# Diffusion trunk on eight cores: key and value tiles begun per scale piece, token squares on ScalarE, later maxima inside attention, fewer modulation pieces in the first FFN

## What was changed

- Modulation and tiles: the scale pieces are awaited one by one. After each, two of the eight contraction slices of the scaled weights are made, and TensorE does these slices of tiles 0 to 3. For the context tiles the tokens are scaled instead of the weights. The loads are in another order (weights and tokens ahead of the pieces), with 7 buffers for the pieces instead of 4.
- Squares: the tokens are loaded a second time, as rows (`xn`, ten loads of 0.5 MB), and ScalarE squares and sums them by its accumulator. The squares on TensorE and their transposition are gone.
- Evictions: values of latent tokens leave PSUM by ScalarE; their bias is added behind the attention. The last multiplication of the keys' norm and the copies for the second score product move to GpSimd. Query norms are computed once for all four groups instead of per group.
- Maxima: only those of the first pair of key heads are taken ahead of the attention, 1024 keys at a time and the last 256 apart. Those of the second pair are 26 chunks inside the first ten steps of the attention. The maxima reach the operand by a copy from PSUM and not by a DMA.
- Modulation pieces: 11 on TensorE, 16 in the attention, 17 in FFN 0, 4 in FFN 1 (before 8, 18, 22, 0).

```diff
 EARLY = 2 * D // AU
-NR = NU - EARLY
+LATE = 3
+NPE = EARLY + LATE
+NR = NU - NPE
 WINDOWS = (2, 4, 8, 16)
...
-        EU = [4, 5, 6, 7, 0, 1, 2, 3]
-        ATT_ROWS = 18
+        EU = [4, 5, 6, 7, 0, 1, 2, 3] + list(range(EARLY, NPE))
+        ATT_HALVES = [1] * 9 + [3] + [2] * 10
+        ATT_ROWS = sum(ATT_HALVES) // 2
+        FFN0_ROWS = range(2, 2 + NR - NG - ATT_ROWS)
         NMX = NKV * 5
         MAXW = [P] * 4 + [NQ - 4 * P]
+        CHUNKS = [(j, b, c, 1) for j in (2, 3) for b in range(5) for c in range(2)] + [(j, b, 2, 2 if b < 4 else 1) for j in (2, 3) for b in (0, 2, 4)]
+        NCH = len(CHUNKS)
...
+            def token_rows(t):
+                if t >= 2:
+                    sp.wait_ge(xsq_ready, t - 1)
+                sp.dma_start(xn[t % 2][:, :], xn_d[:, t * D:(t + 1) * D]).then_inc(xn_in[t % 2], 16)
...
                 sp.dma_start(slot[g % NS][:, :], ffn_d[g]).then_inc(ffn_in[g % NS], 16)
 
             sp.dma_start(cst[:, :], cst_d[:, :]).then_inc(cst_in, 16)
-            for i in range(4):
-                early(i)
             sp.dma_start(wkv[:, :, :], wkv_d[:, :, :]).then_inc(wkv_in, 16)
             tokens(0)
+            early(0)
+            early(1)
             tokens(1)
-            for i in range(4, 8):
-                early(i)
+            early(2)
+            early(3)
+            early(4)
+            token_rows(0)
+            token_rows(1)
+            early(5)
+            early(6)
+            early(7)
             tokens(2)
             tokens(3)
+            token_rows(2)
+            token_rows(3)
...
+            sp.dma_start(grow[:, :, :], tab_d[:, 2 * LT * HD:].rearrange("p (z d) -> p z d", z=2)).then_inc(tab_in, 16)
+            sp.dma_start(own[:, :], own_d[:, :]).then_inc(tab_in, 16)
+            token_rows(4)
+            token_rows(5)
+            sp.wait_ge(rows_ps, 8)
+            sp.dma_start(wq[:, :, :], wq_d[:, :, :]).then_inc(wq_in, 16)
+            token_rows(6)
+            token_rows(7)
             tokens(4)
...
+            token_rows(8)
+            token_rows(9)
+            sp.wait_ge(kq_ps, 4)
+            sp.dma_start(adl[0][:, :, :], ada_d[EARLY]).then_inc(ada_in[1], 16)
+            sp.wait_ge(kv_done, 8)
+            sp.dma_start(adl[2][:, :, :], ada_d[EARLY + 2]).then_inc(ada_in[3], 16)
...
-                if g >= 5 and r < NR:
+                if g >= 5 and r < NR - NG:
                     rows(r)
                     r += 1
...
+                if NI + NS + 1 <= g < NI + NS + 1 + NG:
+                    if g == NI + NS + 1:
+                        sp.wait_ge(pl_ps, FT)
+                        sp.wait_ge(nss_ready, 3)
+                    rows(g - (NI + NS + 1) + NR - NG)
...
+                k = krc[b % 2][:, :, :].rearrange("p i (h d) -> p (i h) d", d=HD)
+                pool.tensor_tensor(k, k, kn1[b % 2][:, :].unsqueeze(2).broadcast_to([P, 2 * NKV, HD]), ALU.mult).then_inc(krn_ready, 1)
...
+            def squares(t):
+                act.wait_ge(xn_in[t % 2], 16 * (t // 2 + 1))
+                act.activation(xn[t % 2][:, :], xn[t % 2][:, :], ACT.Square, scale=float(D) ** -0.5, accum_out=rt[:, t:t + 1]).then_inc(xsq_ready, 1)
...
+            def high_weights(k0, k1):
+                if k0 == 0:
+                    act.wait_ge(wkv_in, 16)
+                act.wait_ge(gain_ready, k0 + 2)
+                for k in range(k0, k1):
+                    act.activation(wkh[:, k, :], wkv[:, k, :], ACT.Copy, scale=nA[:, 0, k:k + 1]).then_inc(wkh_ready, 1)
+
+            def values(t):
+                act.wait_ge(kv_done, t + 1)
+                act.wait_ge(r_ready, t // 2 + 1)
+                act.wait_ge(kraw_ready, t + 1)
+                act.activation(vt[:, t, :], ps[:, TILE_BANK[t], AU:2 * AU], ACT.Copy, scale=rt[:, t:t + 1]).then_inc(v_free, 1)
...
+                    c = slice(z * HQ, (z + 1) * HQ)
+                    act.activation(oT[:, jp, c], oT[:, jp, c], ACT.Identity, bias=vb[:, jp:jp + 1]).then_inc(o_ready, 1)
 
             for s in range(2 * KT):
                 for a in range(2):
@@ -603,9 +699,15 @@
...
-            for k in range(FT):
-                dve.tensor_scalar(wc[:, k, :], wkv[:, k, :], nA[:, 1, k:k + 1], None, ALU.mult).then_inc(wc_ready, 1)
-            for k in range(FT):
-                dve.wait_ge(wkh_ready, k + 1)
-                dve.scalar_tensor_tensor(wkl[:, k, :], wkv[:, k, :], nA[:, 0, k:k + 1], wkh[:, k, :].bitcast(fp32), ALU.mult, ALU.subtract).then_inc(wkl_ready, 1)
...
+            def scales(e):
+                f = slice(FT + 2 * e, FT + 2 * e + 2)
+                k = slice(2 * e, 2 * e + 2)
+                dve.wait_ge(mod_sum, e + 1)
+                both = mod_cols(FT + 2 * e, FT + 2 * e + 2)
+                ab = cst[:, C_AB + FT + 2 * e:C_AB + FT + 2 * e + 2]
+                step(dve.tensor_tensor(modc[:, k], both[:, :, 1], ab, ALU.add))
+                link(dve.tensor_tensor(mod[:, f], both[:, :, 0], ab, ALU.add))
+                nw = cst[:, C_NW + 2 * e:C_NW + 2 * e + 2]
+                dve.scalar_tensor_tensor(nA[:, 0, k], mod[:, f], 1.0, nw, ALU.add, ALU.mult).then_inc(gain_ready, 1)
+                dve.scalar_tensor_tensor(nA[:, 1, k], modc[:, k], 1.0, nw, ALU.add, ALU.mult).then_inc(gain_ready, 1)
+                if e == 0:
+                    dve.wait_ge(x_in[0], 16)
+                dve.wait_ge(gain_ready, 2 * e + 2)
+                for m in range(2 * e, 2 * e + 2):
+                    dve.tensor_scalar(xr[0][:, m, :], xr[0][:, m, :], nA[:, 1, m:m + 1], None, ALU.mult).then_inc(xc_ready, 1)
+
+            def low_weights(e):
+                for m in range(2 * e, 2 * e + 2):
+                    dve.wait_ge(wkh_ready, m + 1)
+                    dve.scalar_tensor_tensor(wkl[:, m, :], wkv[:, m, :], nA[:, 0, m:m + 1], wkh[:, m, :].bitcast(fp32), ALU.mult, ALU.subtract).then_inc(wkl_ready, 1)
...
             def key_sums(b):
...
+            def maxima(m):
+                b = m % 5
+                dve.wait_ge(mx_ps, m + 1)
+                dve.reduce_max(mx[0:MAXW[b], 0, m:m + 1], wide(MX_BANK[m % 2], 2)[0:MAXW[b], :], axis=AX.X).then_inc(mx_red, 1)
+
             query_rest(0)
+            maxima(0)
+            query_rest(1)
+            keys(8)
+            maxima(1)
+            keys(9)
+            key_rope(4)
+            maxima(2)
             key_sums(4)
-            query_rest(1)
+            maxima(3)
...
+            def negated(jp, last):
+                v = slice(10 * jp, 10 * (jp + 1))
+                for e in last:
+                    link(dve.tensor_tensor(mx[:, 0, v], mx[:, 0, v], mx[:, e, v], ALU.max))
+                dve.tensor_scalar(mneg[:, v], mx[:, 0, v], -1.0, None, ALU.mult).then_inc(mneg_ready, 1)
+
+            for j in range(2):
+                dve.wait_ge(mf_ps, j + 1)
+                dve.reduce_max(mx[:, 1, 5 * j:5 * j + 4], wide(MX_BANK[j], 2).rearrange("p (b n) -> p b n", n=XW), axis=AX.X).then_inc(mf_red, 1)
+            dve.wait_ge(mf_ps, 3)
+            dve.reduce_max(mx[0:MAXW[4], 1, 4:10:5], ps[0:MAXW[4], TR_BANK[4], :].rearrange("p (j n) -> p j n", n=XW), axis=AX.X).then_inc(mf_red, 1)
+            dve.wait_ge(mf_red, 3)
+            negated(0, (1,))
...
+            def row_half(h):
+                r, e = divmod(h, 2)
+                u = NPE + r
+                if e == 0:
+                    dve.wait_ge(adr_in[r % NA], 16 * (r // NA + 1))
                 if r == 0:
                     dve.wait_ge(crow_ready, 2)
-                w = adr[r % NA]
-                step(dve.scalar_tensor_tensor(w[:, 0, :], w[:, 0, :], 1.0, crow[:, :], ALU.mult, ALU.mult, accum_out=mraw[:, 2 * u:2 * u + 1]))
-                dve.scalar_tensor_tensor(w[:, 1, :], w[:, 1, :], 1.0, crow[:, :], ALU.mult, ALU.mult, accum_out=mraw[:, 2 * u + 1:2 * u + 2]).then_inc(row_sum, 1)
+                w = adr_of(r)
+                inst = dve.scalar_tensor_tensor(w[:, e, :], w[:, e, :], 1.0, crow[:, :], ALU.mult, ALU.mult, accum_out=mraw[:, 2 * u + e:2 * u + e + 1])
+                if e:
+                    inst.then_inc(row_sum, 1)
+                else:
+                    step(inst)
+
+            def key_chunk(i):
+                j, b, c, m = CHUNKS[i]
+                u = 5 * j + b
+                dve.wait_ge(mc_ps, i + 1)
+                src = ps[0:MAXW[b], COL, :]
+                if c < 2:
+                    dve.reduce_max(mx[0:MAXW[b], c * 2, u:u + 1], src, axis=AX.X).then_inc(mc_red, 1)
+                else:
+                    dve.reduce_max(mx[0:MAXW[b], 1, u:u + m], src[:, 0:m * XW].rearrange("p (b n) -> p b n", n=XW), axis=AX.X).then_inc(mc_red, 1)
...
+                if s == 2 * KT - 3:
+                    columns_taken(2 * NPE, 5 * FT)
                     gain_of(2, 1, mod[:, 4 * FT:5 * FT]).then_inc(modB_ready, 1)
-                if 1 <= s <= ATT_ROWS:
-                    row_unit(done)
-                    done += 1
+                for e in range(3):
+                    if chunk < NCH and s < KT:
```

(211 more changed lines are left out.)

674 lines of the change are left out of this document (349 added, 325 removed).

## What the kernel has to compute

```python
for i in range(2):                      # layer 0 mixes by attention, layer 1 by pooling
    sh1, sc1, g1, sh2, sc2, g2 = split(silu(c) @ ada_w[i] + ada_b[i], 6)       # latent tokens
    csh1, csc1, ... = the same from c_ctx                                      # context tokens
    hx = rmsnorm(x, norm_w[i, 0]) * (1 + sc1) + sh1
    hc = rmsnorm(xc, norm_w[i, 0]) * (1 + csc1) + csh1
    if i == 0:
        q, k, v = hx @ wqkv             # 16 query heads, 4 key and value heads, 64 wide
        k, v = [hc @ wkv, k], [.., v]   # 256 context and 1024 latent tokens in one softmax
        q, k = rmsnorm per head, then rope for the latent ones
        dx = softmax(q @ k.T / 8) @ v @ wo
    else:
        dx = pool_mixer(hx)             # centred windows of 2, 4, 8, 16, then a grouped matmul
    x = x + g1 * dx
    h = rmsnorm(x, norm_w[i, 1]) * (1 + sc2) + sh2
    x = x + g2 * (silu(gate) * val) @ w_down     # gate, val = depthwise conv of h @ w_up, width 3
return rmsnorm(x, final_norm)           # D = 1024, hidden 2816, all float32
```

## The kernel as it stood

| what | before |
|---|---|
| time, median of 3 runs | 625.9 us (625.14 to 626.26) |
| the profiled execution | 623.47 us, span of its slowest core (core 0) 621.7 us |
| spans of the 8 cores | 621.7, 617.6, 606.6, 601.6, 608.7, 602.6, 604.6, 608.2 us |
| their mean granted TensorE clock | 0.843, 0.841, 0.928, 0.925, 0.918, 0.926, 0.886, 0.875 |
| busy on core 0 | PE 550.6 (89%), PE weight load 461.7, DVE 344.0 (55%), ACT 196.8 (32%), POOL 16.9 |
| moved by DMA on core 0 | 139.88 MB, mean 225 GB/s |
| chain of waits by engine | PE 68%, DMA 13%, DVE 13%, ACT 3% |

### Profiler output for the unedited kernel

How to read it: one execution, slowest core, us unless ns; L and a number is a source line. 1 busy time by engine, 2 the same in 40 slices (tenths; PEclk the granted TensorE clock), 3 DMA queues, 4 the chain that set the end, 5 groups by cost and what they waited for, 6 DMA issues and landing times.

```text
span 621.7 us, 8695 instructions; the slowest of 8 cores (601.6 to 621.7 us)
## 1 busy us (share of the span) xinstructions
PE 550.6 (89%) x3464; PEld 461.7 (74%) x3464; DVE 344.0 (55%) x727; ACT 196.8 (32%) x385; POOL 16.9 (3%) x23
## 2 busy tenths in 40 slices
PE   5999799878477799999799999999975789999995
PEld 3646478776343555558799999999964679999994
DVE  1330264855559983661265555554545766666665
ACT  2342435231720134431231111111122455444443
POOL 0000200000000000000100000000000410000000
PEclk9688778778758689999788888888896889999998
DMA  8997600000498097874499999999999305999800
GB/s 262 333 344 235 237 1 1 0 1 0 114 320 310 17 335 263 295 247 165 140 316 346 344 346 339 347 351 323 348 343 337 145 1 198 309 320 312 318 2 34
DMA packets 15944, 139.88 MB, mean 225 GB/s; under 512 B 1808, under 2 KB 1952, under 8 KB 2848
## 3 DMA queue, kind: packets, MB, share of 16 engines
q1 hardware_dynamic: 15872, 139.32, 66.4%
q10 hardware_dynamic: 32, 0.00, 0.0%
HBM read 138.79 MB, written 0.52 MB: 224 GB/s over the span
## 4 chain that ended last, share of the span: by engine, by line
PE 68%; DMA 13%; DVE 13%; ACT 3%; issue 2%; SPq 1%; DVEq 0%; ACTq 0%
PE ps L1320 25%; DMA adr<-adr_dram 9%; PE ps L1329 5%; PE ps L1342 5%; DMA xr<-xk_dram 4%; PE ps L1231 4%; DVE mx L853 4%; PE ps L1278 3%; PE ps L1051 3%; PE ps L1056 3%; PE ps L1219 3%; PE ps L1057 2%; PE ps L1058 2%; PE ps L1242 2%; PE ps L1220 2%
## 5 line engine op out<-in xcount | busy, mean ns | idle before, releaser
L1320 PE MATMUL ps<-h,slot 128*128 128x147 f32 (+1 forms) x1408 | 193.5, 301 | 6.4 <-DVE h L920 6.4
L1320 PEld LDWEIGHTS ps<-h,slot 128*128 128x128 f32 x1408 | 190.8, 207 | 8.9 <-issue 7.3
L624 ACT ACTIVATE cu<-ps,cst 128x145 f32<-128x145 f32 (+1 forms) x88 | 40.7, 465 | 127.8 <-PE ps L1320 127.7
L865 DVE SCALAR_TENSOR_TENSOR adr<-adr,crow 128x1024 f32<-128x1024 f32 x40 | 48.9, 1222 | 52.4 <-DMA adr<-adr_dram 52.4
L1329 PE MATMUL ps<-gt,slot 128*128 128x145 f32 x352 | 56.8, 325 | 7.6 <-DVE gt L947 7.6
L1329 PEld LDWEIGHTS ps<-gt,slot 128*128 128x128 f32 x352 | 54.2, 223 | 8.3 <-DVE gt L947 8.3
L937 DVE SCALAR_TENSOR_TENSOR cv<-ps,cst,cu 128x145 f32<-128x145 f32 (+1 forms) x88 | 31.4, 357 | 44.5 <-ACT cu L624 44.4
L866 DVE SCALAR_TENSOR_TENSOR adr<-adr,crow 128x1024 f32<-128x1024 f32 x40 | 48.8, 1219 | 0.0
L604 ACT ACTIVATE pr<-ps 128x588 f32<-128x588 f32 x40 | 24.3, 656 | 36.5 <-PE ps L1220 36.5
L1056 PE MATMUL ps<-wkh,xh 128*128 128x512 f32 x64 | 31.1, 485 | 3.7 <-DVE vt L721 3.7
L630 ACT ACTIVATE sg<-cv 128x145 f32<-128x145 f32 (+1 forms) x44 | 14.0, 317 | 63.5 <-DVE cv L938 63.5
(11 more groups left out here) (192 smaller groups left out, 703.3 us busy)
## 6 DMA issues: line engine op xcount, KB each, us to landing
slot<-ffn_dram SPq DMA_DIRECT2D x44, 1536.0 KB, 18.6
adr<-adr_dram SPq DMA_DIRECT2D x40, 1024.0 KB, 17.4
ada<-ada_dram SPq DMA_DIRECT2D x8, 1024.0 KB, 19.5
xr<-xk_dram SPq DMA_DIRECT2D x5, 1024.0 KB, 26.8
wq<-wq_dram SPq DMA_DIRECT2D x1, 4096.0 KB, 14.6
wo<-wo_dram SPq DMA_DIRECT2D x2, 2048.0 KB, 27.7
wkv<-wkv_dram SPq DMA_DIRECT2D x1, 2048.0 KB, 22.8
poolw<-pool_dram SPq DMA_DIRECT2D x1, 1024.0 KB, 24.8
```

Source lines behind the costliest of these rows:

```text
L624: act.activation(cu[g % 2][z][:, 0:w - 2], ps[:, 2 * (g % 2) + z, 1:w - 1], ACT.Identity, bias=cst[:, cw(l, 3, z) + i:cw(l, 3, z) + i + 1] ...
L865: step(dve.scalar_tensor_tensor(w[:, 0, :], w[:, 0, :], 1.0, crow[:, :], ALU.mult, ALU.mult, accum_out=mraw[:, 2 * u:2 * u + 1]))
L1320: mm = pe.matmul(ps[:, 2 * (g % 2) + z, 0:w], slot[g % NS][:, c:c + P], h[:, k, a:b], start=k == 0, stop=k == FT - 1)
```

## On the chip

Faster: a run takes 6.3% less time than it did.

The changed kernel took 586.18 us in the median of 4 executions (584.9 to 603.49), the kernel before 625.52 us (4 executions): 0.937 of the time, with a 95% interval of 0.9329 to 0.9412. The profiled execution took 587.29 us.

A forecast was written before the change was run, and what follows sets the result against it. The prediction saw a chain of waits ahead of the attention, TensorE full in the attention, and full load queues in FFN 0 with TensorE busy on core 0. Sum: -15 -12 -17 +9 -4 = -39, so 587 us, range 570 to 604.

The forecast's parts named there:

- the way to the first score: Ahead of the attention: bias about 15 us earlier, another 12 us up to and over the queries, 17 us from maxima.
- this stage 4 us on the slowest core: FFN 0: of 15 us less loading, core 0 at clock 0.83 uses only about 4 us, its last piece's wait.
- 15 us on a core at full clock: FFN 0: 5 MB fewer loads, 15 us at 340 GB/s, which a core at clock 0.97 can use.
- the bias of the tiles 15 us earlier: Front: tiles 0 to 3 run while pieces land and square sums leave TensorE, so the bias comes about 15 us earlier.
- that second part: From the bias to and over the queries: evictions, norms and copies moved off VectorE, another 12 us less.
- the queries begin at 135 us: Front of the kernel before: the chain was read as having the queries begin at 135 us, after the bias at 71.
- the second term: Attention: 26 chunks add about 9 us, as VectorE must fit 26 reductions and the pieces' halves in ten steps.
- The first term: Front: ten maxima leave, ten shrink from 1280 to 1024 keys, against new tails; 28.8 us becomes about 12, less 17.
- forecast as unchanged: FFN 1: takes 8 more passes off the chain, with no time gained and no term in the sum.

## Afterwards

### Why the total came out right, and which of its steps did not

The forecast was 587 us for a measured 586.2, down by 39 us. Direction and total held, but that the total fits to 1 us is luck: the steps did not hold, and their misses cancel. Between the slowest cores of the two profiles FFN 0 gave 25 us more than forecast, the way to the first score 13 us less (31 instead of 44), and the attention and FFN 1 cost 14 us more (13.3 and 9.8 instead of 9 and 0).

**The main cause of the gain is the load queue of FFN 0**: with five pieces less in it the last piece is there 37 us earlier, and the stage from FFN 0 to FFN 1 got 29 us shorter (193.2 to 164.5 us on the slowest cores), by far the largest change of any stage. The forecast gave this stage 4 us on the slowest core, since there TensorE was busy for 155 of 162 us at a clock of 0.83, and 15 us on a core at full clock. It fell by 29 to 30 us on both. The forecast read "TensorE is busy" as "TensorE sets the time", although the same stretch showed a core at 0.97 with 132 us of work; that core took 195 us from FFN 0 to FFN 1 (190 to 195 us on the four at full clock), the one at 0.83 took 193. At 0.81 TensorE needed 7.2 us a tile, at full clock 6.0, and the pieces landed 7.7 us apart; the last one landed 166.0 us after the start of FFN 0 on both cores. In the queue of loads each modulation piece of 1.05 MB stands behind one 1.57 MB slot of weights, so a piece less takes 2.62 MB off the way of the last one, which is 7.7 us at 340 GB/s, and not the 3.1 us of its own megabyte. The last piece was taken 168.4 us after the start of FFN 0 before, and 131.2 us after the change: 37 us, near the 38.5 us that five times 7.7 gives. Tiles then held it at 29.

How much of the 29 us the number of pieces gives by itself: with five pieces left out of the kernel before, the stage took 181.6 us on the cores at 0.81, where TensorE had become the limit, and 174 to 177 us at full clock, 11 and 16 to 19 us less, and that kernel was 13.8 us faster than before (610.8 against 624.6 us). In the changed kernel, with the first piece in tile 0 in both, 22 pieces took 192.0 us and 17 took 174.9 us (medians of the cores), 17 us less. So the number of pieces is shown to be the cause of 11 to 19 us. With five pieces put back and, by the same edit, the first taken in tile 0 instead of tile 2, the stage took 190.9 us on cores at full clock and 192.1 us on cores at 0.81: 28 of the 29 us were gone.

About 10 us are left, and the traces show where most of them lie. The change also lets VectorE take the first piece two tiles later, so the last is taken in tile 18 and not in tile 16, and behind it one up part is still to run and not three. Between a core at full clock of the kernel before with five pieces left out and the slowest core of the changed kernel this made 8.4 us of 9.6. Undone alone, it cost 3 us in the median of the cores (174.9 against 171.9 us) in a job where all cores went back and forth between 0.81 and full clock, and 4 us on the two cores with the least time at 0.81; its worth at full clock wasn't measured. The forecast had no term for it.

**The start.** The forecast had the bias of the tiles 15 us earlier. It came 4 us later on the slowest core and 9 us later at full clock: the parts of tiles 0 to 3 now stand ahead of it in TensorE's order. What they save comes back behind it: from the bias to the last query matmul 51 us instead of 71 at full clock. For that second part the forecast took off 12 us. Both together were forecast at 27 us; a core at full clock got 12, the slowest core 23, as it had stood at 0.81 before. The forecast also had the queries begin at 135 us; that line of the chain is a later group of them, and the first query matmul started at 114.2 us on the slowest core before and at 100.4 us after.

**The maxima.** Forecast: 17 us off the front, 9 us onto the attention. With all maxima ahead of the attention again, the first score came 17.1 us later and the first half of the attention was 11.2 us shorter, all of the attention and output projection 12.4 us; the kernel took 610.8 instead of 605.2 us. So the second term was too small by 2 to 3 us: in a step of 4.35 us instead of 3.07, three chunks take turns in one PSUM bank, VectorE's passes over the pieces stand between their reductions, and each chunk of TensorE waits for the reduction of the one ahead. The first term has the right size, though not the same content: the 17 us of the forecast were also to hold what the shorter reductions of the first ten save, which this run did not undo. The traces alone would have hidden this: from the last query matmul to the first score they show only 6 to 8 us of gain, because the change also put three more pieces and their columns there. What the attention grew by beyond the 12.4 us, to 13.3 and 16.0 us in the traces, isn't settled.

**FFN 1** was forecast as unchanged, its eight more VectorE passes being off the chain. It took 7 to 10 us more. The passes are free; the load of the first piece isn't. It is issued only when the down part of tile 1 has freed a slot (474.9 us), lands 12.6 us later, and VectorE, TensorE behind it, waits 13.4 us for it at tile 3. Taken from tile 7 on, the stage was back at 121.9 us.

**The clock** was not in the sum, and it carried 12 of the 36 us between the slowest cores of the two profiles. Before, cores 0 and 1 stood at a granted clock of 0.81, where it wasn't at its half level, from 33 to 193 us and from 288 to 447 us; in the profile after, no core ever did. At 0.81 the front took 13 us longer (first score at 210 us against 197), while FFN 0 lost nothing before the change, its last piece coming no earlier on a core at full clock. The changed kernel, executed again in another job, took 605.2 us in eight executions; in the profiled one all cores went back and forth between 0.81 and full clock, with 84 to 122 us at 0.81 in FFN 0 and 40 to 80 us in FFN 1, and its slowest core took 175.0 and 139.9 us for these stages instead of 164.5 and 131.9. With fewer pieces the clock does count in FFN 0. The kernel before took 622.0 us in that job. The gain was 17 us there, 24 us between cores that were at full clock in both profiles, and 36 us (39 between the medians) in the first job, where in the profiles only the kernel before had the low clock. What brings a core to 0.81 stays open: 32 more warm-up matmuls in the kernel before didn't take it away (625.1 against 624.6 us, with four cores at 0.81 up to the attention), and that the change by itself keeps the clock up is refuted by the repeat. The Trainium skill, TensorE: Matmul & The Clock Gate, section Seeing it yourself, names beside the two levels of 1.2 and 2.4 GHz a third at 13/16 of full clock, which it puts down to a limit on current that takes a whole die. The level agrees with the 0.81 here; the whole die doesn't: before the change cores 0 and 1 had it and cores 2 and 3 of the same die had not, and the measurement decides.

### What to carry to other kernels

Where a load that someone waits for stands in one queue with others, price its removal with everything that is loaded ahead of it per round, and look for the engine that waits for it on a core at full clock too: an engine that is busy all the time on a slow core may only fill a time that the queue sets. Then count what still has to run once the last load has been taken. A wait moved to a later stage brings its load with it; see when that load is issued, not only whether the engine has time for the work. And read the granted clock of every core before comparing two kernels: a second measurement on another occasion turned 39 us of gain into 17.

### What the runs showed of the hardware

- A granted clock of 0.81 came in two forms. In the profile before it held for 160 us (from 288 to 447 us on core 0, with one drop to half clock), in the later job it took turns with full clock: on core 4 of the changed kernel four stretches of 15 us and one of 62 between 297 and 437 us. It came and went while TensorE did the same work: in that job TensorE was busy for 147 of 147 us throughout. In the same 26 us a core at 0.81 did 155 matmuls and one at 1.00 did 184.
- It comes in pairs of cores: 0 and 1, 6 and 7 in the profile before, and in all nine traces cores 0 and 1, 2 and 3, 4 and 5, 6 and 7 had their time at 0.81 in FFN 0 alike to within 7 us, while two pairs of one die could differ by all of it (0 us on cores 0 and 1 and 153 to 159 us on cores 2 and 3, with 22 pieces in the changed kernel).
- With TensorE busy for 147 of 147 us at 0.84, the loads still ran at 336 GB/s, and at 335 GB/s with the clock at 0.98 in the changed kernel's first profile: the low clock of TensorE took nothing from the load queue.
